# 64 bytes between two rings of weight tiles in SBUF, in a float32 block chain on one core

**Profile.** The page is one execution under the profiler, slowest core; times in us unless marked ns, Lnnn a source line. Parts: engine busy times, 40 slices in busy tenths (PEclk is TensorE's granted clock), DMA queues, the critical chain, the costliest instruction groups (busy, mean ns, idle before and its releaser), DMA issues.

```text
span 1137.7 us, 21055 instructions
## 1 busy us (share of the span) xinstructions
PE 1104.6 (97%) x9014; PEld 1066.2 (94%) x9014; DVE 779.1 (68%) x1248; ACT 549.4 (48%) x916; POOL 84.9 (7%) x49
## 2 busy tenths in 40 slices
PE   7999999999999999899699999999999999999998
PEld 6879889999999999899699999999997789999998
DVE  4688556758988655999776665666766747766643
ACT  5566445545554345433454444554346645444432
POOL 3324211000000000001010000020000001000000
PEclk9999999999999999999899999999998998999999
DMA  9333345425555466664155544585341004655452
GB/s 360 138 139 119 111 152 181 149 74 186 207 177 176 159 206 251 243 242 149 44 187 215 185 165 154 182 312 176 100 148 38 1 1 148 222 186 177 150 187 81
DMA packets 30621, 184.29 MB, mean 162 GB/s; under 512 B 3392, under 2 KB 5056, under 8 KB 14528
## 3 DMA queue, kind: packets, MB, share of 16 engines
q1 hardware_dynamic: 29088, 179.68, 45.4%
q10 hardware_dynamic: 1440, 3.28, 0.9%
HBM read 180.84 MB, written 1.05 MB: 160 GB/s over the span
## 4 chain that ended last, share of the span: by engine, by line
PE 82%; DVE 13%; ACT 2%; issue 1%; DMA 1%; SPq 0%; DVEq 0%; ACTq 0%
PE bank L497 81%; DVE low_ring L1132 3%; DVE conv L1479 2%; ACT high_ring L1964 1%; PE bank L938 1%; DMA c<-in_c 1%; DVE mqk L1226 1%; DVE nsa_small L1682 1%; DVE conv L1489 1%; DVE h_lo L1152 0%; DVE nsa_w L1708 0%; DVE x L1176 0%; ACT h_hi L1983 0%; DVE kc L1273 0%; DVE x L1467 0%
## 5 line engine op out<-in xcount | busy, mean ns | idle before, releaser
L1964 ACT ACTIVATE high_ring<-raw_ring 128x1024 fp32r<-128x1024 f32 (+2 forms) x346 | 318.8, 969 | 386.3 <-PE bank L497 382.3
L497 PE MATMUL bank<-h_hi,high_ring 128*128 128x256 f32 (+1 forms) x1584 | 447.2, 282 | 7.2 <-DVE h_lo L1152 7.2
L497 PE MATMUL bank<-h_lo,high_ring 128*128 128x256 f32 (+1 forms) x1584 | 443.4, 280 | 0.0
L497 PE MATMUL bank<-h_hi,low_ring 128*128 128x256 f32 (+1 forms) x1584 | 443.3, 280 | 0.0
L1132 DVE TENSOR_TENSOR low_ring<-raw_ring,high_ring 128x1024 fp32r<-128x1024 f32 (+2 forms) x327 | 361.5, 1145 | 114.4 <-ACT high_ring L1964 114.3
L497 PEld LDWEIGHTS bank<-h_hi,high_ring 128*128 128x128 f32 (+1 forms) x1584 | 301.4, 190 | 9.3 <-issue 6.6
L497 PEld LDWEIGHTS bank<-h_lo,high_ring 128*128 128x128 f32 (+1 forms) x1584 | 301.8, 191 | 0.4 <-issue 0.2
L497 PEld LDWEIGHTS bank<-h_hi,low_ring 128*128 128x128 f32 (+1 forms) x1584 | 301.4, 190 | 0.3
L497 PE MATMUL bank<-hidden_hi,high_ring 128*128 128x256 f32 x528 | 145.7, 276 | 0.0
L497 PE MATMUL bank<-hidden_lo,high_ring 128*128 128x256 f32 x528 | 145.7, 276 | 0.0
L497 PE MATMUL bank<-hidden_hi,low_ring 128*128 128x256 f32 x528 | 145.7, 276 | 0.0
(11 more groups left out here) (300 smaller groups left out, 1550.3 us busy)
## 6 DMA issues: line engine op xcount, KB each, us to landing
raw_ring<-in_ffn_in SPq DMA_DIRECT2D x44, 1024.0 KB, 4.8
raw_ring<-in_w_up SPq DMA_DIRECT2D x22, 1024.0 KB, 4.8
raw_ring<-in_ffn_out SPq DMA_DIRECT2D x32, 704.0 KB, 4.2
raw_ring<-in_w_in SPq DMA_DIRECT2D x11, 1024.0 KB, 7.5
raw_ring<-in_w_down SPq DMA_DIRECT2D x16, 704.0 KB, 4.1
raw_ring<-in_nsa_in SPq DMA_DIRECT2D x10, 1024.0 KB, 6.0
raw_ring<-in_wkv_x SPq DMA_DIRECT2D x8, 1024.0 KB, 4.8
raw_ring<-in_conv_in SPq DMA_DIRECT2D x8, 1024.0 KB, 5.3
```

The lines of the kernel that those rows point to most:

```text
L497: return pe.matmul(out, lhs, rhs, start=start, stop=stop, skip_group_check=True)
L1964: act.activation(hi[:, ks, :], raw[:, ks, :], ACT.Copy).then_inc(S["weights_hi"], 1)
```

**Old kernel.**

| | us |
|---|---|
| time, median of 2 runs | 1148.45 (1147.83 to 1149.07) |
| the profiled execution's own time | 1139.76 |
| its span in the profile | 1137.7 |
| TensorE busy (matmul) | 1104.6 (97% of the span) |
| TensorE busy (weight load, overlaps the matmuls) | 1066.2 (94%) |
| VectorE busy | 779.1 (68%) |
| ScalarE busy | 549.4 (48%) |
| GpSimd busy | 84.9 (7%) |
| mean granted TensorE clock | 0.983 |

**Reference program.**

```python
def reference(x, mem, ...):
    x = first_block(x, mem, ...)      # mixer, cross-attention, feed-forward
    return second_block(x, ...)       # convolution + feed-forward, sparse attention + feed-forward

def first_block(...):
    h = rmsnorm(x, norm_mix_g[l])
    p = h @ w_in[l]                                        # 1024 x 2824
    # sliding-window attention and a chunked mLSTM on slices of p
    x = x + concat([attn_out, mlstm_out]) @ w_out[l]       # 1024 x 1024
    x = x + cross_attention(rmsnorm(x), rmsnorm(mem), wq_x, wkv_x, wo_x)
    hf = rmsnorm(x, norm_ffn_g[l])
    u = hf @ w_up[l]                                       # 1024 x 5632
    g = causal_depthwise_conv(u[..., :2816], ...)
    x = x + (silu(g) * u[..., 2816:]) @ w_down[l]          # 2816 x 1024

def second_block(...):
    for i in range(2):                                     # i = 0: convolution, i = 1: sparse attention
        x = x + mixer_i(rmsnorm(x))
        gate, up = split(rmsnorm(x) @ ffn_w_in[i])         # 1024 x 5632
        x = x + (silu(gate) * up) @ ffn_w_out[i]           # 2816 x 1024
```

**Patch.** A tensor of 16 float32 words (64 bytes a partition) that nothing reads or writes is allocated between `high_ring` and `low_ring`, and `align` shrinks by the same 16 words. `low_ring` and everything between it and `align` (`x`, `squares`, `vecs`, the constants, `small`, the rope tables, `norm_diag`, `scale_rows`) move up by 64 bytes; `raw_ring` and `high_ring` ahead of it and `h` and all tiles behind `align` stay where they were. No instruction, wait or transfer is added or taken away.

```diff
         raw_ring = sb("raw_ring", RAW_SLOTS * UNIT)
         high_ring = sb("high_ring", SPLIT_SLOTS * UNIT, F32R)
+        sb("ring_gap", 16)
         low_ring = sb("low_ring", SPLIT_SLOTS * UNIT, F32R)
         x = sb("x", KT * T)
         squares = sb("squares", KT * T)
...
         scale_rows = sb("scale_rows", T)[:, :]
-        sb("align", 24)
+        sb("align", 8)
```

**Outcome.** Slower: a run takes 2.2% more time than it did.

The kernel became slower: 1164.16 us (median of 11 runs, 1159.76 to 1169.12) against 1142.01 us before (10 runs, 1131.97 to 1154.2), ratio 1.0219, 95% interval 1.018 to 1.0259. The profiled executions have spans of 1157.4 us and 1137.7 us, 19.7 us apart. The ratios in this text compare fast runs alone: runs over 1.5% above the fastest one of their kernel are left out, which drops the slowest runs of before, so a ratio can read up to 0.7% above the quotient of the medians (here 1.0194).

A forecast was written before the change was run, and what follows sets the result against it. The prediction took TensorE to bound the kernel, 82% of the chain being matmuls, gapless in the dense projections. Its likeliest case added nothing, giving 1149 us; alternatives were 1138, 1159 and 1179 us, the range 1134 to 1170 us.

The forecast's parts named there:

- likeliest case: Dense matmuls: loads of low weights stay hidden behind the running matmul at either address; nothing changes, 1149 us; within 2%: 0.83.
- The moved `x` and constants: Off the path: some nanoseconds more or less per access at their new addresses were held not to affect the time.
- the writes into the low ring: VectorE's writes, 1145 ns each: off the path, since VectorE waited 114.3 us for ScalarE ahead of them.
- the small slow case: Matmuls on `h` and `hidden`: each one beside a low load falls to the slower pace, 10 us, about 1159 us.
- The strongest way to the slow side: Displaced low tile clashes with the activations' stream; all three matmuls of each triple slow down, 30 us, 1179 us.
- the two paces: Same matmul shape: 113.3 ns in the up-projection, 118.1 ns in cross-attention's output projection; operand addresses may choose between them.
- The other direction: New offset frees something the present pace hides, a similar 5 ns per low matmul: 1138 us, a guess by symmetry.

**Why the prediction's range held and its likeliest case did not.**

**The cause.** Weights and activations lay an odd number of 64-byte pieces apart, and the padding brought one tile in three, the low weights, to an even number. With the activations alone moved by 64 bytes, so that all weights agree with them, the kernel took 1173.63 us against 1143.91 us (ratio 1.029); with weights and activations moved together it took 1147.15 us (ratio 1.0032); with 128 bytes of padding instead of 64 it took 1136.13 us against 1145.74 us (ratio 0.9954). TensorE's own reading of the displaced low weights is needed for the loss: with the padding in place, but high weights loaded in place of low ones in most triples, the kernel took 1145.43 us. So the 1164.16 us with the padding, against 1142.01 us before, are the price of the distance between low weights and activations in steps of 64 bytes. Why the chip charges for it isn't shown by these runs.

**What bounds the kernel** was read rightly: TensorE, in gapless bursts. The time went with the distance between matmul starts, at a granted clock of 1.00 in the stretches compared: in the traced executions a mean of 113.5 ns with a span of 1134.1 us (128 bytes of padding), 114.1 ns with 1137.7 us (before), 118.2 ns with 1157.4 us (after) and 120.0 ns with 1171.5 us (activations moved alone). The moved `x` and constants were rightly held to be harmless: with these moved and the rings left, 1146.34 us against 1145.74 us. So were the writes into the low ring, 1145 ns before and after.

**The step that failed** was the likeliest case, that the loads of low weights are hidden behind the running matmul at either address and nothing changes (1149 us, with a chance of 0.83 for within 2%). A weight load of 0.19 us that runs beside a matmul isn't free of the matmul: where both read is part of the pace. With high weights loaded instead of the displaced low ones the loss was gone, 1145.43 us.

**The price of the small slow case was mis-sized.** It let only the matmul beside a low load fall to the slower pace, 2112 x 4.8 ns = 10 us. The trace shows that all three matmuls of a triple lose: the mean steps in the down-projections, from the first matmul of a triple to its second, to its third and on to the next triple, are 119.0, 119.5 and 116.2 ns, where before all were 113 to 114 ns.

**The strongest way to the slow side was what happened.** It said that the displaced low tile would clash with the activations' stream and drag all three matmuls to the slower pace, 30 us, 1179 us. The mean pace came true (118.2 ns) and the sum was too large. With the matmuls of the two traced executions paired in order, some 5710 steps that took 113.3 ns before lost 4.9 ns each, which is 28 us, and the rest of the dense work, most of it at 117.8 ns already, lost 0.8 us. Against that, the matmuls in stretches at the lower granted clock were 6.8 us cheaper in after (mean granted clock 0.989 against 0.983; the runs of before vary from 0.980 to 0.991, so that this is the draw of two executions), and the steps with waits and between small matmuls were 2.8 us shorter. That makes 19 us of the spans' 19.7 us.

**Luck.** That the time lies within 1134 to 1170 us is luck in part: the case that came about was priced at 1179 us, outside the range. It came in lower because the starting value was high, 1148.45 us over two runs against 1142.01 us over ten, and because a part of the matmuls of before was at the slower pace already.

**What the two paces were** was misread. The prediction took 113.3 ns as the large stages' and 118.1 ns as a small stage's, perhaps by its tile. In fact a burst draws one of them and keeps it: in executions with the old distances between rings and activations (the other tensors moved, or all moved together) two of the three up-projections ran at 511 or 512 matmuls in 60 us, the third at 532; in the traced execution of before all three ran at 532. Three blocks at some 6.8 us each would make the spread of the runs of before, 1131.97 to 1154.2 us; that their draws differ is inferred, as each kernel has one trace.

**The other direction**, some 5 ns to be freed on each low matmul, didn't come with 64 bytes. It came in another form with 128: the slower pace no longer lasted, and the median was 1136.13 us against 1145.74 us before.

**What to carry to other kernels.**

Where TensorE runs gapless with one weight load for each matmul, read the pace from the distance of the starts, in a stretch that is 100% busy, and compare it between stages; a few nanoseconds on thousands of matmuls are per cents. If one form of matmul shows two paces, or a pace above the best that you have seen for it, look at the addresses of the stationary and of the moving tile, and shift one of them by 64 and by 128 bytes. A small tensor that is inserted or resized anywhere ahead of them can do this by accident, so keep the alignment of such tiles explicit. Where equal runs of one kernel spread by 2%, a median of two is no starting value.

**What the runs showed of the hardware.**

- For float32r tiles whose slices are multiples of 512 bytes, the distance between stationary and moving tile counted in steps of 64 bytes: with the tiles an odd multiple of 64 bytes apart a matmul of 128 x 256 took 113.3 or 117.8 ns, at an even one 118.7 or 120.0 ns (both rings moved) or 120.0 ns (activations moved), and with one load of three at an even one 118.2 ns as a mean. Shifts of 64 bytes on either side and of 128 bytes on one were tried; that the rule is one modulo 128 is read from these.
- At the distances of before there are two stable paces. In the traces of before, of the other tensors moved, of all moved together and of high weights loaded in place of low ones, 72 of 145 bursts of at least 20 steps ran at 113.3 ns and 73 at 117.8 ns, and none changed after its first dozen steps, in bursts of up to some 1500 matmuls. What chooses isn't shown. With 128 bytes between the rings all 37 bursts of the one trace settled on the quicker pace within ten steps, and ten runs lay within 7.4 us; why the slower pace doesn't last there is open. Which of the activation streams a low load collides with is open too.
- The Trainium skill, page "SBUF — State Buffer", section "A bandwidth-pool intuition that's wrong (but worth ruling out)", lists for TensorE a "2nd independent read port for LDWEIGHTS". If that is read as a load that doesn't touch the stream beside it, these runs disagree: the pace of the matmuls moved by up to 6.7 ns with the address of what is loaded beside them, against what is streamed.
- The Trainium skill, page "TensorE: Matmul & The Clock Gate", section "Wait — 56ns, not 53.3ns?", gives N ÷ 2.4 GHz plus some 2.5 ns for the distance of the starts of back-to-back matmuls at full clock. By it a matmul of 256 columns would take 109.2 ns, an estimate; the best sustained distance in these traces, with a float32r weight load for each matmul, is 113.3 ns.
